# Products of a stage's first half-panel ordered by feature chunk, among the turns of the tokens

## The diff under test

In the eight stages TensorE no longer turns all chunks first. `by_chunk` turns four (all eight where the stage's first weights are not rounded early: the memory stage and the router), waits for the high weights, and then goes chunk by chunk: for chunk c all output blocks of the first half-panel, with `h_hi` and `h_lo`; after every second chunk the next two are turned. The products with `w_lo` follow, block by block. The dense stage's wait for the low weights moves behind the products with high ones.

```diff
--- before.py
+++ after.py
@@ -418,7 +418,7 @@
                 for step in side.get(r.first - runs[0].first + p + 2, ()):
                     step()
 
-    def products(self, pe, m, by_chunk=False):
+    def products(self, pe, m, turn=None):
 
         k, nc, r = self.k, self.k.nc, m.r
         begins, ends = m.j % r.acc == 0, m.j % r.acc == r.acc - 1
@@ -437,6 +437,11 @@
                 rounds = ((k.hi_ready, ((w_hi, src[0]), (w_hi, src[1]))), (k.lo_ready, ((w_lo, src[0]),)))
             else:
                 rounds = ((None, ((k.ring[:, m.slot, 0:nk * width].rearrange("p (k c) -> p k c", k=nk), src),)),)
+            if turn and h == 0:
+                by_chunk(pe, turn, self.features_split, k.hi_ready, m.halves + 1,
+                         k.ps[:, 2 * m.bank, 0:(1 if r.kind == "R" else width // P) * r.n].rearrange("p (o n) -> p o n", n=r.n),
+                         (lambda c, o: k.w_hi[:, b, c * width:c * width + P]) if r.kind == "R" else
+                         (lambda c, o: w_hi[:, c, o * P:(o + 1) * P]), src, 4 if self.begins_early(self.at) else DC)
             for o in range(width // P if kind == "F" else r.tiles):
                 if r.kind == "R":
                     out = k.ps[:, 2 * m.bank, 0:S]
@@ -455,10 +460,10 @@
                 closes = ends and not (r.by_rows and h == 0)
                 for n, c in ((n, c) for n in range(len(rounds)) for c in range(nk)):
                     ready, passes = rounds[n]
+                    if turn and h == 0 and n == 0:
+                        continue
                     if ready and o == 0 and c == 0:
                         pe.wait_ge(ready, m.halves + (h + 1))
-                    if by_chunk and h in (0, r.by_rows) and o == 0 and n == 0:
-                        pe.wait_ge(self.features_split, first_row + c + 1)
                     if r.pieces and m.j < 2 * r.acc and h in (0, r.by_rows) and o == 0 and n == 0 \
                             and (first_row + c) % 4 == 0:
 
@@ -473,6 +478,7 @@
                         last = nc.tensor.matmul(out, lhs, rhs, start=(opens and n == 0 and c == 0 and i == 0),
                                                 stop=(closes and n == len(rounds) - 1 and c == nk - 1
                                                       and i == len(passes) - 1
+                                                      and not (turn and h == 0 and kind == "F" and o < width // P - 1)
                                                       and (r.bias is None or kind == "F")))
                 if r.bias is not None and closes and kind == "T":
                     row = r.bias(m.p) if r.kind == "FT" else r.bias(m.p)[:, at:at + width]
@@ -553,15 +559,12 @@
                 turn_identity(k, first_turns, 7)
                 for step in (beside or {}).get(0, ()):
                     step()
-                if features:
-                    for c in range(DC):
-                        turn(c)
                 for r in runs:
                     if not beside and not features:
                         self.each(pe, r, lambda m: self.products(pe, m))
                         continue
                     for p in range(r.count):
-                        self.products(pe, self.place(r, 0, p), by_chunk=features and r is runs[0] and p == 0)
+                        self.products(pe, self.place(r, 0, p), turn=turn if features and r is runs[0] and p == 0 else None)
                         if not beside:
                             continue
                         for step in beside.get(r.first - runs[0].first + p + 2, ()):
@@ -597,6 +600,21 @@
 
         self.at += 1
 
+
+
+def by_chunk(pe, turn, split, ready, n_ready, out, weights, parts, turned=4):
+
+    for c in range(turned):
+        turn(c)
+    pe.wait_ge(ready, n_ready)
+    for c in range(DC):
+        pe.wait_ge(split, c + 1)
+        for o in range(out.shape[1]):
+            for i, x in enumerate(parts[0:2]):
+                pe.matmul(out[:, o, :], weights(c, o), x[:, c, :], start=(c == 0 and o == 0 and i == 0), stop=False)
+        if c % 2 and c - 1 + turned < DC:
+            turn(c - 1 + turned)
+            turn(c + turned)
 
 
 def turn_identity(k, n, bank):
@@ -1574,29 +1592,33 @@
 
         @st.block.tensor
         def _(pe):
-            for c in range(DC):
-                turn(c)
-
             def expert(e):
                 for c in range(per):
                     m = stream.place(r, e, c)
                     for h in range(2):
-                        pe.wait_ge(k.lo_ready, m.halves + (h + 1))
+                        first = c == 0 and h == 0
+                        if not first:
+                            pe.wait_ge(k.lo_ready, m.halves + (h + 1))
                         b = (m.buffer + h) % 2
                         w_hi, w_lo = stream.part(k.w_hi, b, m), stream.part(k.w_lo, b, m)
                         if c < gu:
                             if h == 0 and later(e, c // 2):
                                 pe.wait_ge(product_ready, e * gu + (c - 1))
                             passes = ((w_hi, h_in[0]), (w_hi, h_in[1]), (w_lo, h_in[0]))
+                            if first:
+                                by_chunk(pe, turn, features_split, k.hi_ready, m.halves + 1,
+                                         k.ps[:, 0, :].rearrange("p (f n) -> p f n", f=2),
+                                         lambda kk, f: w_hi[:, kk, f * P:(f + 1) * P], h_in)
+                                pe.wait_ge(k.lo_ready, m.halves + 1)
                             for f in range(2):
                                 for kk in range(DC):
-                                    if c == 0 and h == 0 and f == 0:
-                                        pe.wait_ge(features_split, kk + 1)
                                     for i, (w, src) in enumerate(passes):
+                                        if first and i < 2:
+                                            continue
                                         last = nc.tensor.matmul(k.ps[:, 2 * (c % 2) + h, f * S:(f + 1) * S],
                                                                 w[:, kk, f * P:(f + 1) * P], src[:, kk, :],
                                                                 start=(kk == 0 and i == 0),
-                                                                stop=(kk == DC - 1 and i == 2))
+                                                                stop=(kk == DC - 1 and i == 2 and not (first and f == 0)))
                         else:
                             f0, rows = (c - gu) * 4, r.rows(c)
                             if h == 0:
```

## The program it belongs to

```python
def rmsnorm(x, g, eps=1e-6):
    xf = x.astype(jnp.float32)
    y = xf * lax.rsqrt(jnp.mean(xf * xf, axis=-1, keepdims=True) + eps)
    return y.astype(x.dtype) * g
...
        h = rmsnorm(x, norm_pre[l]) * (1.0 + scale[:, None]) + shift[:, None]
        proj = h @ w_in[l] + b_in[l]
```

## The kernel as it stood

| | |
|---|---|
| median of three runs | 3049.48 us (3047.07 to 3053.18) |
| the profiled execution | 3049.26 us, its span 3047.5 us |
| TensorE busy | 2958.9 us, 97% of the span |
| VectorE, ScalarE busy | 1978.1 us, 1534.5 us |
| mean granted TensorE clock | 0.988 |
| the 16 + 16 turns with gain in one stage (L697) | 3.5 us from first to last start |
| the 16 turns without gain (L695), two stages | 1.94 us |
| spacing of products of 128 x 256 (L473, L1596) | 0.12 us; 0.21 us at half clock |

### One profiled run, no edit

One profiled execution on the slowest core, in us unless ns is written; L12 is line 12 of the kernel. 1 busy time (PEld: TensorE's weight loads), 2 busy tenths in 40 slices (PEclk: granted clock), 3 DMA queues, 4 the chain that ended last, 5 costly groups with the idle time before them and its releaser, 6 DMA issues. The chain is left out here.

```text
span 3047.5 us, 43684 instructions
## 1 busy us (share of the span) xinstructions
PE 2958.9 (97%) x18226; PEld 2592.2 (85%) x18226; DVE 1978.1 (65%) x2215; ACT 1534.5 (50%) x1723; POOL 44.5 (1%) x40
## 2 busy tenths in 40 slices
PE   8999998999999999999999999999999999999998
PEld 8799896888888889978888888898798888996898
DVE  4557645566656556758898896545556656877755
ACT  4543355365545444647777774433434445432453
POOL 0001003000000000000000000000000000000000
PEclk9999998999999999999999999999999999999999
DMA  6348640278657556769999996532344153445242
GB/s 225 109 148 275 227 160 31 116 282 285 233 194 279 200 173 209 247 207 345 349 370 348 356 362 224 193 125 84 138 152 153 43 173 132 170 140 166 68 161 97
DMA packets 199231, 605.79 MB, mean 199 GB/s; under 512 B 19191, under 2 KB 62841, under 8 KB 155770
## 3 DMA queue, kind: packets, MB, share of 16 engines
q1 hardware_dynamic: 193994, 587.14, 54.3%
q0 software_dynamic: 3456, 12.58, 1.3%
q10 hardware_dynamic: 1584, 3.26, 0.4%
HBM read 601.90 MB, written 1.05 MB: 198 GB/s over the span
## 5 line engine op out<-in xcount | busy, mean ns | idle before, releaser
L2370 DVE TENSOR_TENSOR w_lo<-ring,w_hi 128x2048 fp32r<-128x2048 f32 x304 | 696.0, 2292 | 271.9 <-ACT w_hi L2194 267.3
L360 DVE TENSOR_TENSOR w_lo<-ring,w_hi 128x2048 fp32r<-128x2048 f32 (+2 forms) x209 | 469.3, 2247 | 457.7 <-ACT w_hi L351 456.9
L2194 ACT ACTIVATE w_hi<-ring 128x2048 fp32r<-128x2048 f32 x304 | 581.2, 1916 | 321.3 <-PE ps L2056 146.9
L351 ACT ACTIVATE w_hi<-ring 128x2048 fp32r<-128x2048 f32 (+2 forms) x209 | 392.6, 1879 | 617.3 <-PE ps L473 460.4
L473 PE MATMUL ps<-h_hi,w_hi 128*128 128x256 f32 x1616 | 405.4, 288 | 8.0 <-PEq L173 4.5
L473 PE MATMUL ps<-h_lo,w_hi 128*128 128x256 f32 x1616 | 400.4, 284 | 0.0
L473 PEld LDWEIGHTS ps<-h_hi,w_hi 128*128 128x128 f32 x1616 | 312.5, 193 | 12.5 <-issue 8.0
L473 PEld LDWEIGHTS ps<-h_lo,w_hi 128*128 128x128 f32 x1616 | 312.7, 193 | 0.3
L473 PE MATMUL ps<-h_hi,w_lo 128*128 128x256 f32 x1616 | 229.2, 285 | 0.9 <-DVE w_lo L360 0.9
L2050 PE MATMUL ps<-w_hi,h_hi 128*128 128x512 f32 x560 | 222.0, 396 | 2.0 <-DVE arena L2423 1.7
L2050 PE MATMUL ps<-w_hi,h_lo 128*128 128x512 f32 x560 | 218.5, 390 | 0.0
(11 more groups left out here) (587 smaller groups left out, 5661.3 us busy)
## 6 DMA issues: line engine op xcount, KB each, us to landing
ring<-in_moe_w_gate_up SPq DMA_DIRECT2D x224, 1024.0 KB, 5.0
ring<-in_moe_w_down SPq DMA_DIRECT2D x112, 1024.0 KB, 4.9
ring<-in_w_in SPq DMA_DIRECT2D x58, 1024.0 KB, 6.5
ring<-in_w_in_even SPq DMA_DIRECT2D x30, 1024.0 KB, 6.8
ring<-in_dense_w_gate_up SPq DMA_DIRECT2D x22, 1024.0 KB, 7.8
ring<-in_w_in_odd SPq DMA_DIRECT2D x16, 1024.0 KB, 6.5
arena<-in_w_ada POOLq DMA_DIRECT2D x24, 512.0 KB, 5.1
ring<-in_b_w_in SPq DMA_DIRECT2D x12, 1024.0 KB, 6.8
```

What stands on the lines that cost most here:

```text
L351: k.nc.scalar.activation(self.part(k.w_hi, b, m), src, ACT.Copy).then_inc(k.hi_ready, 1)
L360: k.nc.vector.tensor_tensor(self.part(k.w_lo, b, m), src, self.part(k.w_hi, b, m).bitcast(F32), ALU.subtract).then_inc(k.lo_ready, 1)
L2194: nc.scalar.activation(high(g, h), raw(g, h), ACT.Copy).then_inc(k.hi_ready, 1)
L2370: nc.vector.tensor_tensor(low(g, h), raw(g, h), high(g, h).bitcast(F32), ALU.subtract).then_inc(k.lo_ready, 1)
```

## Expected

TensorE was taken to bound the touched stages: 4.5 us lost in five stage starts, 0.5 us gained in the stage with shifts, perhaps 1 us of clock loss, about +5 us; forecast 3054.5 us, range 3048 to 3062.

## Measured

The edit hardly moved the run time (+0.19%).

| | before | with the change |
|---|---|---|
| median of 22 runs each | 3047.72 us (3040.31 to 3053.18) | 3054.23 us (3044.93 to 3060.26) |
| ratio, 95% interval | | 1.0019 [1.0011, 1.0027] |
| the profiled execution, its span | 3049.26 us, 3047.5 us | 3053.46 us, 3051.7 us |
| mean granted clock | 0.988 | 0.988 |

What follows compares the result with a forecast made beforehand.

Steps and rivals of the forecast that it cites:

- the projection with gates: Start of the other gate stage: the new order was to lose 0.9 us there.
- the dense stage: Start of the dense stage: a loss of 1.4 us, with nothing for the new order to win back.
- the first block's projection: First projection's start: first half-panel done about 0.9 us later, the last turn ending near 53.0 instead of 50.3.
- the two stages with plain transposes: Starts of these two stages: a loss of 0.65 us each.
- the memory stage: Start of the memory stage: no change, because it keeps all turns first.
- 1 us was allowed for the clock: Elsewhere in the kernel: some clock loss was to add perhaps 1 us.
- How the turns cost: First projection: TensorE stops 0.7 us after four turns; later turns hold back ScalarE and VectorE, so TensorE waits again.
- What the order alone could win back: Stage starts: small waits, about 0.5 us in the first projection, as much or more with plain transposes, nothing in dense.
- That it reaches the end: Touched stages: TensorE bounds them, so each microsecond it idles at their start should reach the end.
- The stage with shifts: Its start: products of two blocks fill some of the waits (1.0 us twice); 0.5 us gained, within 1.5 either way.
- The way to a clear loss that was named: Other five stages: added waits also halve the clock, 5 x 1.6 = 8 us on top of 4, 3061.5 us; slower 0.34.

## Review

### Why the prediction was right in the sum, and where its terms were wrong

The forecast was 3054.5 us, 5 us more than before and inside 0.2%, with a range from 3048 to 3062 us; measured were 3054.23 us and a ratio of 1.0019 [1.0011, 1.0027], which is 5.8 us. Most of the reason held, three of its terms did not, and the total owes something to luck: in the eight stage starts that the change touches 4.0 us were forecast and 3.76 measured, because the projection with gates came out 1.74 us better than forecast and the dense stage 0.84, the first block's projection 0.28, the two stages with plain transposes together 0.32 and the memory stage 0.25 us worse. Outside the starts 1 us was allowed for the clock; the two profiled executions differ there by 0.4 us.

**The main cause: the last turns come late.** With all eight chunks turned first and the new order of products kept, the kernel took 3041.95 us, 0.22% less than before [0.06% to 0.38%]. With the turns late and the old order kept it took 3059.68 us, 0.44% more [0.32% to 0.57%]. So the change is a gain and a larger loss. Over the eight stage starts, each from its first turn to the first product of the second half-panel, the new order with all turns first takes 6.06 us less than the kernel before, while the whole change takes 3.76 us more. The difference is 9.8 us, and 9.5 us of it lie in the six starts where the change puts four turns behind products. The clock does not explain it: in the eight starts the two traces stand at half clock for almost the same time, 7.31 us with all turns first and 6.64 us with the change. Against the kernel before it matters: that one stood at half clock for 12.97 us in the starts, so by an estimate 2.8 of the 6.06 us are clock, and they came back as half clock elsewhere (83.6 us in the whole trace against 77.1).

**How the turns cost (right).** Products need the low parts, low parts need the high parts, and these need the turns. It was said that four turns end before the first low part is there, so that TensorE stops for 0.7 us, and that the later turns, queued behind products, hold back ScalarE and VectorE until TensorE waits for the last pair too. The traces show 0.65 us and 0.50 us in the first block's projection, and ScalarE idle for 1.88 and 1.00 us between pairs. That stage is 1.61 us longer than with all turns first (11.00 against 9.39), and the two waits are nearly all of it: by the starts of TensorE's instructions they are 0.90 us (48.59 to 49.52, where turn and product follow each other within 0.03 us with all turns first) and 0.66 us (54.10 to 54.88, at a spacing of 0.12). Turning six chunks first, and two among the products, brings the stage back to 9.39 us, so it is not the change between turns and products that costs. What the order alone could win back was read rightly too: about 0.5 us was forecast for this stage, as much or more with plain transposes and nothing in the dense stage; with all turns first these gained 0.43, 0.57, 0.56 and 0.01 us.

The Trainium skill says (TensorE: Matmul & The Clock Gate, The mechanism) that matmuls are strictly first in, first out. The trace agrees: TensorE idled for 0.65 us up to 49.52 while the next two turns, which wait for nothing, stood behind the first products and began at 50.54. The Trainium skill also says (Perfetto Trace Analysis, Tensor Engine Instruction) that the profiler's ends of matmuls are estimates; here a product is listed with 0.28 us while the next starts 0.12 us after it, which is why the waits are smaller in the list (0.65 and 0.50 us) than by the starts.

**That it reaches the end (right).** TensorE bounds these stages. The dense stage's first turn moved from 186.73 to 188.04 us, 1.31 later, of which 1.18 is what the first block's projection lost and 0.14 was there at that projection's start. Over the whole profiled executions 3.76 us were lost in the starts and the span grew by 4.2 us.

**The dense stage (right side, term too small: 1.4 us forecast, 2.24 measured).** The step that failed looked at the features alone; it left out the weights. ScalarE rounds the second half of the weights only after its last high part, VectorE takes the rest after that, and this stage waits for the low weights before any product of the second half. The timeline with the change (ScalarE, VectorE, TensorE):

```profile
195.41 1.91 ACT L351 ACTIVATE w_hi<-ring 128x2048 fp32r<-128x2048 f32 x1
...
197.35 2.29 DVE L360 TENSOR_TENSOR w_lo<-ring,w_hi 128x2048 fp32r<-128x2048 f32 x1 [0.92 <-ACT w_hi L351]
...
199.69 0.38 PE L1618 MATMUL ps<-h_hi,w_hi 128*128 128x256 f32 x1 [0.47 <-DVE w_lo L360]
```

Before, that rounding began at 191.31 us, 4.6 us after the first turn; here 7.4 us after it, and TensorE waits for what follows from it. With all turns first it began 4.6 us after the first turn again, and the stage took 9.40 us. Of the 0.84 us that were missed, 0.28 us were missed in the first block's projection too; the 0.56 us left are close to the 0.47 us of this wait.

**The projection with gates (wrong side: 0.9 us lost was forecast, 0.84 us gained).** The step counted its turns at full speed, as in the stages that had been looked at. The kernel before enters this stage after 3.0 us of idling and turns at half clock. Its timeline of TensorE, and the busy time of its first turns and of the whole start (clock: third number from the end), before:

```profile
385.79 6.74 PE L697 MATMUL ps<-diag,x_tokens 128*128 128x128 f32 x32 [3.02 <-PEq L173]
```

```profile
386.00:389.50 3.50, 3.50 (x17) 3.50 (x18) 0.76 (x2) 0.84 (x2) 0.00 (x0) 0.50 0.73 231
```

```profile
385.79:398.55 12.76, 12.74 (x80) 12.44 (x81) 5.80 (x9) 5.16 (x9) 0.00 (x0) 0.76 0.21 68
```

and the timeline and clock with the change:

```profile
389.43 3.56 PE L715 MATMUL ps<-diag,x_tokens 128*128 128x128 f32 x16 [3.47 <-PEq L173]
393.01 0.36 PE L614 MATMUL ps<-h_hi,w_hi 128*128 128x256 f32 x1
...
398.38 0.38 PE L614 MATMUL ps<-h_hi,w_hi 128*128 128x256 f32 x1 [0.50 <-DVE h_lo L740]
```

```profile
389.43:401.35 11.92, 11.39 (x81) 11.03 (x81) 5.21 (x9) 5.16 (x9) 0.00 (x0) 0.86 0.23 75
```

The 16 instructions of four turns took 3.6 us here, about what all 32 take at full clock, so the first low part was there when they ended and nothing was waited for at 393.01; the other turns ran after the clock had risen. A mean clock of 0.76 over 12.76 us before and of 0.86 over 11.92 us with the change means, as an estimate, 3.1 and 1.7 us lost to half clock. That is 1.4 us saved, more than the 0.84 us gained: at the same clock the stage would have lost about 0.6 us, on the side that was forecast. With all turns first the stage took 11.26 us; the moment at which the clock rises differs from trace to trace, so what the late turns cost here is not settled.

**The stages with plain transposes (right):** 0.65 us each forecast, 0.80 and 0.82 us measured.

**The stage with shifts (0.5 us gained was forecast, 0.65 measured, by another path, and it did not last).** The forecast let product work fill the waits; in fact the waits grew from 2.0 to 2.8 us, and what paid was the clock: before, 3.2 us ran at 0.50 of the clock, 1.2 GHz, behind the waits, worth 1.6 us, and with the change none did. But the clock fell later instead. Busy time and clock (third number from the end) behind this stage's start, before and with the change:

```profile
2432.33:2455.00 22.67, 22.67 (x167) 22.59 (x166) 4.81 (x3) 10.57 (x14) 0.00 (x0) 0.85 0.53 186
```

```profile
2434.92:2458.00 23.08, 23.08 (x157) 23.00 (x156) 4.81 (x3) 9.34 (x14) 0.00 (x0) 0.78 0.52 182
```

That is 6.8 us at half clock before and 10.2 us with the change. From this stage's first turn to the end of the kernel the traces took 628.82 us before, 629.78 us with the change and 627.35 us with all turns first (where the waits are 0.55 and 0.31 us, and the start takes 10.78 us instead of 13.65): what the start gained by the clock was given back behind it.

**The way to a clear loss that was named, half clock in five more stages, did not come.** The granted clock was 1.00 through the starts of the first block's projection, the dense stage and both stages with plain transposes, and in the projection with gates it was higher than before, 0.86 against 0.76. The stages with plain transposes lost 0.80 and 0.82 us all the same, by waits.

What stays open is where the clock falls. The stretches between the eight starts hold the same program and still differ by up to 3 us between traces; the traces show half clock there. From the even stage's second half to the odd stage's first turn it took 355.03 us before, with 6.8 us at half clock, 352.04 with the change, with none, and 353.44 with all turns first, with 3.4. Why it fell in one execution and not in the next is not shown, so the whole kernel's difference is known only within its interval.

### What to carry to other kernels

When a producer's output passes through two other engines before the same producer needs the result, issue the whole first step early and reorder only the consumers: here the products by chunk over all output blocks gained 0.22% with the turns left in front (part of it by a higher clock), and lost 0.19% with half of the turns put among them. Before putting products in front of work that other engines wait for, ask what this delays downstream: two turns put behind 1.0 us of products (49.52 to 50.54 us) left ScalarE idle for 1.88 us. Look at each stage where a change acts, its clock included: the same edit moved the eight stages between +2.24 and -0.84 us. And follow a gain to the end of the kernel before counting it: 0.65 us won at the start of the third block was a loss of 0.96 us by the end of the kernel.

### What had not been expected of the hardware

Waits of about the same sum did not always end at half clock. Before, 1.03 + 1.00 us of waiting was followed by 3.2 us at 0.50; with the change 1.43 + 0.34 + 1.06 us in the same stage left the clock at 1.00; with late turns and the old order 1.43 + 0.23 + 0.28 + 1.50 us was followed by 0.50 again. All five traces hold the same 10.2 us at half clock within 34 us of that stage's first turn: the two that fell to it in the start (before, and late turns in the old order) held 6.8 us later, the other three 10.2 us, while TensorE was listed as busy throughout. In the memory stage, after the same wait of 2.73 us, the products were at half speed from the first one on before, but with the change the first three followed each other by 0.23, 0.12 and 0.11 us (20.12, 20.35, 20.47, 20.58) and the slow ones came after. What decides it was not tried.
